# Second attention: the pass of the keys' low part on 64 rows of the array, once for each half of the keys

**Profiler page.** One profiled execution on the slowest core, in us unless ns is written; L12 is line 12 of the kernel. 1 busy time (PEld: TensorE's weight loads), 2 busy tenths in 40 slices (PEclk: granted clock), 3 DMA queues, 4 the chain that ended last, 5 costly groups with the idle time before them and its releaser, 6 DMA issues. The chain is left out here.

```text
span 2198.5 us, 29977 instructions
## 1 busy us (share of the span) xinstructions
PE 2088.7 (95%) x10653; PEld 1756.5 (80%) x10661; DVE 1293.2 (59%) x1872; ACT 952.3 (43%) x1691; POOL 991.4 (45%) x723
## 2 busy tenths in 40 slices
PE   6999999889998999999999988989999999999997
PEld 6888887778787788888888867768888888887886
DVE  4443704867447743434379797789997865225532
ACT  4332215556224434343455654248884445444011
POOL 1333424443345688888840312210002569885344
PEclk9999998999999999999999999999999999999999
DMA  4233422363612122222244434210001102333331
GB/s 154 64 114 115 130 67 42 67 133 54 158 58 87 29 58 68 77 68 77 68 158 145 148 86 134 97 30 1 1 1 35 39 24 55 115 96 106 106 125 77
DMA packets 185892, 179.49 MB, mean 82 GB/s; under 512 B 27556, under 2 KB 147088, under 8 KB 184336
## 3 DMA queue, kind: packets, MB, share of 16 engines
q1 hardware_dynamic: 157568, 107.51, 16.9%
q10 hardware_dynamic: 19216, 46.99, 5.8%
q0 software_dynamic: 8960, 23.07, 4.8%
HBM read 150.81 MB, written 49.81 MB: 91 GB/s over the span
## 5 line engine op out<-in xcount | busy, mean ns | idle before, releaser
L1221 POOL TENSOR_SCALAR w_hi<-w_raw 128x1024 fp32r<-128x1024 f32 x67 | 76.3, 1139 | 468.9 <-issue 309.1
L1363 PE MATMUL gemm<-h_hi,w_hi 128*128 128x512 f32 x688 | 272.8, 397 | 4.8 <-POOL h_lo L1275 4.8
L1365 PE MATMUL gemm<-h_hi,w_lo 128*128 128x512 f32 x688 | 269.2, 391 | 0.0
L1364 PE MATMUL gemm<-h_lo,w_hi 128*128 128x512 f32 x688 | 268.8, 391 | 0.0
L969 POOL TENSOR_TENSOR w_lo<-wsum,w_hi 128x512 fp32r<-128x512 f32 x160 | 214.5, 1341 | 100.4 <-ACT w_hi L1837 92.4
L1837 ACT ACTIVATE w_hi<-wsum 128x512 fp32r<-128x512 f32 x171 | 108.2, 633 | 182.5 <-POOL wsum L960 94.2
L969 POOL TENSOR_TENSOR w_lo<-w_raw,w_hi 128x512 fp32r<-128x512 f32 x86 | 117.3, 1364 | 138.4 <-ACT w_hi L1837 133.7
L1224 POOL TENSOR_TENSOR w_lo<-w_raw,w_hi 128x1024 fp32r<-128x1024 f32 x67 | 166.2, 2480 | 5.6
L1445 PE MATMUL gemm<-h_hi,w_hi 128*128 128x512 f32 x416 | 162.0, 389 | 0.0
L1446 PE MATMUL gemm<-h_lo,w_hi 128*128 128x512 f32 x416 | 161.9, 389 | 0.0
L1447 PE MATMUL gemm<-h_hi,w_lo 128*128 128x512 f32 x416 | 161.9, 389 | 0.0
(11 more groups left out here) (492 smaller groups left out, 5411.3 us busy)
## 6 DMA issues: line engine op xcount, KB each, us to landing
w_raw<-in_w_in SPq DMA_DIRECT2D x60, 512.0 KB, 4.0
down_sums<-in_ffn_w_down POOLq DMA_DIRECT2D x24, 768.0 KB, 7.1
w_raw<-in_ffn_w_gate SPq DMA_DIRECT2D x22, 512.0 KB, 4.0
w_raw<-in_ffn_w_up SPq DMA_DIRECT2D x22, 512.0 KB, 4.1
w_raw<-down_sums SPq DMA_DIRECT2D x44, 256.0 KB, 2.7
w_raw<-in_ffn_w_down SPq DMA_DIRECT2D x44, 256.0 KB, 2.9
w_raw<-in_w_out SPq DMA_DIRECT2D x16, 512.0 KB, 3.8
sig_spill<-quad ACTq DMA_DIRECT2D x5, 1024.0 KB, 3.8
```

The lines of the kernel that those rows point to most:

```text
L1221: gp.tensor_scalar(hi[:], raw[key % 4][:], 1.0, 0.0, ALU.mult, ALU.add).then_inc(pool_hi, 1)
L1363: mm(o, hi[:, k, m], act[0][:, k, t], start=k == 0, stop=False)
L1364: mm(o, hi[:, k, m], act[1][:, k, t], start=False, stop=False)
L1365: last = mm(o, lo[:, k, m], act[0][:, k, t], start=False, stop=k == kt - 1)
```

**Starting point.**

| what | value |
|---|---|
| time, median of 3 runs | 2196.96 us (2195.51 to 2199.67) |
| time of the profiled execution | 2200.33 us |
| span of the profiled execution | 2198.5 us |
| TensorE busy, share of the span | 2088.7 us, 95% |
| VectorE busy | 1293.2 us, 59% |
| ScalarE busy | 952.3 us, 43% |
| GpSimd busy | 991.4 us, 45% |
| mean granted TensorE clock, share of full speed | 0.978 |
| the scores' 256 matmuls of the second attention (line 1703) | first start 1467.5 us, last start 1665.3 us |

**Task.**

```python
def block_attention(q, k, v):          # second block, S = 1024, HEAD_DIM = 64
    B, S = q.shape[0], q.shape[1]
    n_blk = S // Q_BLOCK               # Q_BLOCK = 128
    scale = 1.0 / math.sqrt(HEAD_DIM)
    ...
    def one_block(q_blk):
        s = jnp.einsum('bhgqd,bhkd->bhgqk', q_blk, kt).astype(jnp.float32) * scale
        p = jax.nn.softmax(s, axis=-1).astype(vt.dtype)
        return jnp.einsum('bhgqk,bhkd->bhgqd', p, vt)
```

**Change tried.** The matmuls with the keys' low part use 64 rows of the array each. The one for keys 0 to 511 takes the queries' high part from rows 0 to 63 of `qp` and the keys' low part from the same rows. The one for keys 512 to 1023 works on rows 64 to 127: the keys' low part is there already, and a copy `qh` of the queries' high part is brought there by a DMA issued from ScalarE's queue, 256 KB for each query block, in two buffers. The copy of the first block is issued once the high parts of all queries are written, that of block c + 1 at the beginning of block c. TensorE waits for the copy at the first head of each block. Both full passes now come first, then the two of 64 rows; each of the four still writes its own 512 columns, in the same two banks. The product q low · k low, which the full pass with part 1 included, is no longer computed.

```diff
+        qh = sbuf("qh", [2, 8, P], 97, F32R)
...
                     banks_free(pe, ("s", j))
+                    g = gemm_bank(("s", j))
                     for s in range(2):
                         t = slice(s * 512, s * 512 + 512)
-                        for part in range(2):
-                            last = mm(gemm_bank(("s", j))[:, t], qp[:, h, hslice(c)], kp[:, h // 4, part, t], start=part == 0, stop=part == 1)
+                        mm(g[:, t], qp[:, h, hslice(c)], kp[:, h // 4, 0, t], start=True, stop=False)
+                    if h == 0:
+                        pe.wait_ge(N["qh_in"], 16 * (c + 1))
+                    mm(g[:, 0:512], qp[0:64, h, hslice(c)], kp[0:64, h // 4, 1, 0:512], start=False, stop=True)
+                    last = mm(g[:, 512:1024], qh[64:P, c % 2, h], kp[64:P, h // 4, 1, 512:1024], start=False, stop=True)
                     last.then_inc(gemm_done[gemm_use["s", j][1]], 1)
...
+            def copy_queries(c):
+
+                if c > 0:
+                    act.wait_ge(N["qh_in"], 16 * c)
+                act.dma_start(qh[64:P, c % 2].bitcast(F32), qp[0:64, :, hslice(c)].bitcast(F32)).then_inc(N["qh_in"], 16)
...
                         step(af(dst, b[:], ACT.Copy), "hi_ready")
+                    if j == 3:
+                        copy_queries(0)
...
                 elif kind == "a2e":
                     act.wait_ge(N["a2_max"], j + 1)
+                    if j % 8 == 0 and j // 8 + 1 < NT:
+                        copy_queries(j // 8 + 1)
```

More of the change, by code:

```diff
@@ L728, in build_program @@
             "ln_sq", "c2_w", "c2_s", "c2_hi", "c2_lo", "idr_ready", "quad_ready",
-            "low_ready", "acc_gained", "comb_sum", "comb_add", "comb_hi", "comb_lo", "w_sum", "w_quarter_hi", "t_copied", "sg_ready", "f_made", "tok_used", "ob_sq", "ob_gained")}
+            "low_ready", "acc_gained", "comb_sum", "comb_add", "comb_hi", "comb_lo", "w_sum", "w_quarter_hi", "t_copied", "sg_ready", "f_made", "tok_used", "ob_sq", "ob_gained", "qh_in")}
         z_out = [sem(f"z_out{i}") for i in range(2)]
```

**Predicted.** TensorE was taken to bound the attention, until VectorE is full. Shared slot −14.7, switches +12, start +1 gave −2 us, or −8 with switches at half; −4 was expected: 2193 us, range 2184 to 2208.

**Effect.** About level: a run takes 0.46% more time than it did.

The changed kernel takes 2209.48 us, median of 4 runs (2205.95 to 2211.91); the kernel before took 2198.32 us beside it (2195.51 to 2200.22, 4 runs). The ratio is 1.0046, 95% interval 1.0034 to 1.0059: slower by 7 to 13 us. The profiled execution of the changed kernel took 2211.91 us, span 2210.1 us, mean granted clock 0.978.

The account below looks back on a forecast made before the run.

Parts of the forecast that it names:

- TensorE sets the pace, its time counts one for one: In the attention TensorE is busy 49.4 of 50 us, so its savings count fully until VectorE is full.
- The limit that was feared: VectorE, busy 46.4 of 50 us, fills up and caps the gain at about 7% of the attention's 198 us, 14 us.
- Two matmuls of 64 rows share a slot of 0.23 us: In each head's scores the two run side by side, saving one 0.23 us slot for 64 heads: 14.7 us.
- A pair of changes of shape costs 0.19 us: Each head's array switch and return cost 0.08 + 0.11 us, 12 us in all, if rows cost what columns cost.
- The start costs 1 us, for the first copy: Before the first scores TensorE waits 0 to 2 us, once, for the first query copy; counted as +1 us.
- Later copies have a block's time and cost nothing: Query copies after the first have a whole block of 25 us to arrive; no cost was counted.
- the strongest way to the other side: The two 64-row matmuls don't overlap and switches cost in full: +12 us, 2209 us; slower by over 0.2% had chance 0.26.

**Why the prediction was wrong.**

Forecast was a small gain, −4 us, with a range of 2184 to 2208 us; measured were 2209.48 us against 2198.32, a loss of 7 to 13 us. **The main cause is the price of changing the array between 128 and 64 rows: 0.35 us for each pair of changes where TensorE sets the pace, of which the shared array gives back only 0.23.** It is shown by three kernels. With both low-part matmuls on the same 64 rows, one behind the other, a head took 3.09 us in place of 2.75 for the same columns (0.35 us for one pair of changes). With two pairs of changes a head and the same matmuls it took 3.48, and the whole kernel 26 us more (2248.86 against 2222.85 us). With the low part back on 128 rows and everything else kept, the distances fell back to 2.75 and the kernel to 2202.18 us.

- *TensorE sets the pace, its time counts one for one.* Nearly right. A net loss of 0.12 us (0.35 − 0.23) shows in full in every second distance (2.75 to 2.87). The ones between grow by 0.05 (3.31 to 3.36): there the fold of an earlier head stands behind the scores, and it had started late before the change too (0.28 us after the last scores matmul, where 0.23 is usual). The one at a block's end stays at 4.24, since there TensorE waits for VectorE anyway. That makes 4 × 0.12 + 3 × 0.05 = 0.63 us a block and 5 us in all. The limit that was feared, a VectorE that is busy all the time, never came into play.
- *Two matmuls of 64 rows share a slot of 0.23 us: −14.7 us.* Right. They start 0.01 us apart or less, and when both were put on the same rows the kernel took 13.4 us more. The Trainium skill, TensorE: Matmul & The Clock Gate, Part 3 (Packing small matmuls — row/col tiling), says that matmuls at different tile positions run concurrently in the array; the trace agrees, with 0.00 to 0.01 us between the starts.
- *A pair of changes of shape costs 0.19 us, 12 us in all, and the forecast took something between that and half of it.* This is the step that failed: the term was sized at half of what a pair costs, 0.35 us, and nothing spoke for going lower still. Each change delays two starts, and the forecast counted one of the two each way: 0.08 us ahead of the first narrow matmul, and 0.11 us from one longer duration (0.50 us in place of 0.39) on the way back. All four stood in the trace before the change, where the array goes to half the columns and back:

```profile
1776.89 0.39 PE L1447 MATMUL gemm<-h_hi,w_lo 128*128 128x512 f32 x1
1777.20 0.33 PE L1752 MATMUL side<-wsT,vv 128*64 128x128 f32 x2
...
1777.20 0.44 PE L1752 MATMUL side<-wsT,vv 128*64 128x128 f32 x4
...
1790.10 0.50 PE L1752 MATMUL side<-wsT,vv 128*64 128x128 f32 x6
1790.53 0.50 PE L1445 MATMUL gemm<-h_lo,w_hi 128*128 128x512 f32 x1
1790.87 0.40 PE L1446 MATMUL gemm<-h_hi,w_hi 128*128 128x512 f32 x1
```

The second and third line are the same start, seen to the second and to the fourth matmul. The narrow matmuls start in pairs 0.01 us apart (they too share the array), and a pair usually follows the last in 0.11 us: six of them last 0.50 us, one alone 0.27. The first narrow one starts 0.31 us after the full one, 0.08 more than usual; the fourth starts at 1777.20 + 0.44 − 0.27 = 1777.37, so the second pair 0.16 us after the first, 0.05 more; the first full one starts 0.20 us after the last narrow one (1790.10 + 0.50 − 0.27 = 1790.33), where the next pair would follow in 0.10, so 0.10 more; and the next full one 0.34 us later, 0.11 more than the usual 0.23. That is 0.08 + 0.05 + 0.10 + 0.11 = 0.34 us for a pair of changes, and rows turned out to cost the same within 0.01. By the Trainium skill, TensorEngine Tiling (Array Packing), Key Properties, a change of tiling mode drains the engine; the later starts at each change agree with that, and it names no price.

- *The start costs 1 us, for the first copy.* Right for the copy (25.73 us for heads 0 to 7 with it, 24.74 without), but too small by a thing that was not thought of: the clock. TensorE waits 3.5 us for VectorE before the first scores (5.2 us where the wait for the copy stood ahead of them), and its clock falls to 0.50 in all kernels. It was low for 10.2 us before the change; for 20.5 us with 64-row matmuls in the first block (three kernels, with and without the copy) and for 27.3 us with twice the changes of shape; for 10.2 us again with full rows in the first block alone (two kernels); and for 13.7 with full rows everywhere and the wait for the copy. Without the copy, putting the first block back on full rows took heads 0 to 7 from 24.74 to 20.77 us. So some 4 us of the profiled loss go with the 64-row matmuls at the start, 0.6 of it by the changes of shape as in any block; the rest comes together with the longer time at 1.2 GHz. The moment at which the clock fell doesn't explain it, since it was 1.4 us before the first scores in both kernels without the copy. This rests on one profiled execution of each kernel: by the median times the same step back gained 2.8 us, within what the intervals allow for no gain at all. Why the clock came back later is open: no run tells the shapes apart from the later timing that they bring.
- *Later copies have a block's time and cost nothing.* Wrong in a small way. They land in time, 3.0 us after their issue and 19 us before TensorE needs them, but issuing one takes ScalarE 0.60 us, its exponential starts late, and one distance a block grows from 3.36 to 3.63 us. Six of these seven copies are issued after head 7, and they cost 1.8 us there; with full rows and the copy kept it was 0.44 us each, 2.7 us (178.89 − 176.16).

Set against the forecast, from the traces: the shared slot and the changes of shape together were put at −2.7 us with the changes at their full 12, and came to +5.0; the rest of the start (the first copy and the clock) was put at 1 and came to 4.0 (25.73 − 21.08, less 0.63 for the changes of shape of the first block); the later copies were put at 0 and came to 1.8. These make 10.8 us, which is how much more time the changed kernel takes from the first scores' group to the last; they add up because they are differences of the same traces, and so are no check on one another. The chance of a slower kernel was put at 0.26; the strongest way to the other side was named as matmuls that do not overlap. They do, and the switches cost more than the slot.

**What to carry to other kernels.**

A shared slot has to be worth more than the change of shape that it needs: here a pair of changes cost 0.35 us and a shared slot of 512 columns gave back 0.23, so two or more such slots (0.46 us) would have to stand between one change and the change back before anything is won, an estimate from these numbers that no run tried. Read the price of a change from the starts, of the first matmul after it and of the next, on the way in and on the way back, and not from one duration. Look at single matmuls there and not at the mean of a group: the mean distance of 0.05 us of the narrow ones hides pairs of 0.01 and 0.10. A DMA issued from an engine that is nearly on the path takes that engine's time (0.60 us here, of which 0.27 to 0.44 showed in the kernel's time), however early the data land.

**What the runs showed of the hardware that was not expected.**

- A change of shape delays two starts, and in both directions. With both matmuls of 64 rows on the same half, the starts follow at 0.33, 0.35 and 0.31 us where 0.23 is usual, and the four small ones behind take 0.06 us more. In the changed kernel the pair starts together, so that the second delay falls on what comes next: 0.42 us from the pair to the transposes is not a dearer way back.
- The same price stands in the kernel before for half the columns: 0.34 us for a pair of changes.
- Two matmuls on different halves of the rows, into two PSUM banks, start within 0.01 us of each other and last 0.50 us each, in place of 0.39; on the same half the second starts 0.35 us after the first and lasts 0.39.
- The clock stayed at 0.50 for 20.5 us at the start of the attention with 64-row matmuls and for 10.2 us with full ones, in one execution of each kernel, though TensorE was busy for 3.83 of 4 us in one stretch of that time (1476 to 1480 us). Elsewhere such a stretch differed between executions with nothing changed there: between 374 and 382 us the clock was low for 6.8 us in the kernel before and 3.4 us in the changed one.
